# Suffix sums of a stick-breaking attention from rounded high and low parts made on GpSimd

### What is the reference?

```python
# stick_breaking_mixer, one block of 128 query rows; B = 1, 16 heads of 64, S = 256
z = einsum('bhtd,bhsd->bhts', q[q0:kend], k[:kend])           # float32
strict = s_idx < t_idx
log_keep = where(strict, log_sigmoid(-z), 0.0)                # minus the softplus of z
suffix = cumsum(log_keep, axis=3, reverse=True) - log_keep    # the sum that the change touches
weights = where(strict, exp(log_sigmoid(z) + suffix), 0.0)
outs.append(einsum('bhts,bhsd->bhtd', weights, v[:kend]))
```

### What was edited?

The softplus of each head is split by GpSimd: `sp_hi` is its copy rounded to the float32r type, and `sp_lo` the rest. The two constant matrices are copied once to float32r. TensorE then makes each suffix product twice, once per part, with float32r operands in place of one product in float32, and waits for GpSimd (`spl_ready`) in place of VectorE (`sp_ready`).

```diff
--- before.py
+++ after.py
@@ -288,7 +288,8 @@
         acum, toend, ea = B(TT, SSM_HEADS), B(SSM_HEADS), B(SSM_HEADS)
         negA = B(SSM_HEADS)
         ssy, rsy = B(8), B(8)
-        second_emb, first_emb = B(TT, D), B(TT, D)
+        second_emb = B(TT, D)
+        first_emb, first_r = B.twin(TT, D)
         emb = [first_emb, second_emb]
         pT = [cols(second_emb[:, 0, 0:512], 2), cols(second_emb[:, 1, 512:1024], 2)]
         state = hn[:, :, :].rearrange("p a b -> p (a b)")
@@ -314,6 +315,8 @@
         absz, expz, lnz, spz, wz = (K(2, 384) for _ in range(5))
         hss_b, hrs_b = K(TT, 8), K(TT, 8)
         o_b = hn
+        sp_hi, sp_lo = cols(first_r[:, 0, 0:768], 2), cols(first_r[:, 1, 0:768], 2)
+        suf_r = cols(first_r[:, 0, 768:1024], 2)
 
 
 
@@ -363,7 +366,7 @@
         zz_ps, ln_ready, sp_ready, suf_ps, we_ready, wm_ready, ob_ps, o_ready = map(sem, (
             "zz_ps", "ln_ready", "sp_ready", "suf_ps", "we_ready", "wm_ready", "ob_ps",
             "o_ready"))
-        out_stored, gate_ready = sem("out_stored"), sem("gate_ready")
+        out_stored, gate_ready, spl_ready = sem("out_stored"), sem("gate_ready"), sem("spl_ready")
         rs_ready, hss_ready, hrs_ready, hssb_ready, hrsb_ready, rsd_ready, rsy_ready = map(sem, (
             "rs_ready", "hss_ready", "hrs_ready", "hssb_ready", "hrsb_ready", "rsd_ready", "rsy_ready"))
 
@@ -1046,6 +1049,15 @@
             norm(3)
             norm(4)
             project(4, hss_b, hrs_b, hssb_ready, hrsb_ready)
+            for i, name in enumerate(("negones", "sufneg")):
+                pool.tensor_copy(suf_r[:, i, :], C(name))
+            for h in range(SB_HEADS):
+                pool.wait_ge(sp_ready, h + 1)
+                if h >= 2:
+                    pool.wait_ge(suf_ps, h - 1)
+                link(pool.tensor_copy(sp_hi[:, h % 2, :], spz[:, h % 2, :]))
+                pool.tensor_tensor(sp_lo[:, h % 2, :], spz[:, h % 2, :], sp_hi[:, h % 2, :].bitcast(F32),
+                                   ALU.subtract).then_inc(spl_ready, 1)
             norm(5)
 
         @block.vector
@@ -2067,12 +2079,15 @@
 
             def suffix(h):
 
-                pe.wait_ge(sp_ready, h + 1)
-                bank, sp_ = banks[h % 4], spz[:, h % 2, :]
-                pe.matmul(bank[:, 128:256], C("negones"), sp_[:, 256:384], start=False, stop=False,
-                          skip_group_check=True)
-                pe.matmul(bank[:, 0:384], C("sufneg"), sp_, start=False, stop=True, skip_group_check=True)\
-                  .then_inc(suf_ps, 1)
+                pe.wait_ge(spl_ready, h + 1)
+                bank, parts = banks[h % 4], (sp_hi[:, h % 2, :], sp_lo[:, h % 2, :])
+                for v in parts:
+                    pe.matmul(bank[:, 128:256], suf_r[:, 0, :], v[:, 256:384], start=False, stop=False,
+                              skip_group_check=True)
+                for v in parts:
+                    ins = pe.matmul(bank[:, 0:384], suf_r[:, 1, :], v, start=False, stop=v is parts[1],
+                                    skip_group_check=True)
+                ins.then_inc(suf_ps, 1)
 
             def outputs(h):
                 pe.wait_ge(we_ready, h + 1)
```

### Where does the old version spend its time?

One profiled execution on the slowest core, in us unless ns is written; L12 is line 12 of the kernel. 1 busy time (PEld: TensorE's weight loads), 2 busy tenths in 40 slices (PEclk: granted clock), 3 DMA queues, 4 the chain that ended last, 5 costly groups with the idle time before them and its releaser, 6 DMA issues.

```text
span 848.2 us, 11761 instructions
## 1 busy us (share of the span) xinstructions
PE 755.3 (89%) x4746; PEld 579.0 (68%) x4746; DVE 425.1 (50%) x734; ACT 341.7 (40%) x517; POOL 100.7 (12%) x118
## 2 busy tenths in 40 slices
PE   3999789799987876859999899889998999898997
PEld 2888568655543423439999788567886888577785
DVE  4665654621111011166778555474669655555563
ACT  5653652110000000046556555524556554856341
POOL 0224000000000000010000465520000404000000
PEclk9999999899999889979999999979999999998799
DMA  9967429679999999982446223113654555311001
GB/s 347 379 202 293 199 93 424 278 314 421 406 418 421 421 421 420 396 306 99 154 158 236 100 100 100 50 49 138 222 187 148 195 171 181 99 50 50 33 17 51
DMA packets 59782, 185.48 MB, mean 219 GB/s; under 512 B 4688, under 2 KB 5456, under 8 KB 48336
## 3 DMA queue, kind: packets, MB, share of 16 engines
q1 hardware_dynamic: 59296, 183.62, 57.2%
q10 hardware_dynamic: 432, 1.10, 0.3%
HBM read 183.66 MB, written 1.05 MB: 218 GB/s over the span
## 4 chain that ended last, share of the span: by engine, by line
PE 71%; DMA 10%; DVE 9%; ACT 5%; issue 2%; POOL 2%; SPq 1%; ACTq 0%; DVEq 0%; POOLq 0%
PE bank L1610 11%; PE bank L1612 11%; PE bank L1611 11%; PE bank L1784 5%; DMA x_residual<-in_w_down 3%; DMA ring<-in_w_gate 3%; DMA arena<-in_w_down 3%; PE bank L1758 3%; PE bank L1879 3%; PE bank L1880 3%; PE bank L1881 3%; PE bank L1826 3%; PE bank L1795 2%; PE bank L2048 2%; DVE ring_r L1076 2%
## 5 line engine op out<-in xcount | busy, mean ns | idle before, releaser
L1076 DVE TENSOR_TENSOR ring_r<-ring,ring_r 128x2048 fp32r<-128x2048 f32 x72 | 164.9, 2309 | 48.6 <-ACT ring_r L639 48.4
L1610 PE MATMUL bank<-ring_r 128*128 128x512 f32 x352 | 140.8, 400 | 18.8 <-DVE ring_r L1076 14.0
L639 ACT ACTIVATE ring_r<-ring 128x2048 fp32r<-128x2048 f32 x72 | 136.8, 1913 | 36.4 <-PE bank L1612 32.8
L1612 PE MATMUL bank<-ring_r,hT_r 128*128 128x512 f32 x352 | 138.9, 395 | 0.0
L1611 PE MATMUL bank<-ring_r 128*128 128x512 f32 x352 | 138.6, 394 | 0.0
L1610 PEld LDWEIGHTS bank<-ring_r 128*128 128x128 f32 x352 | 67.1, 191 | 33.2 <-DVE ring_r L1076 14.0
L1612 PEld LDWEIGHTS bank<-ring_r,hT_r 128*128 128x128 f32 x352 | 66.9, 190 | 14.4
L1611 PEld LDWEIGHTS bank<-ring_r 128*128 128x128 f32 x352 | 67.0, 190 | 13.3
L1784 PE MATMUL bank<-ring,arena 128*32 128x256 f32 x640 | 65.8, 395 | 9.0 <-DMA ring<-in_w_gate 9.0
L1338 DVE TENSOR_TENSOR wr<-bank,wr 128x256 f32<-128x256 f32 x8 | 3.4, 424 | 129.8 <-ACT wr L762 129.8
L1784 PE MATMUL bank<-arena 128*32 128x256 f32 x384 | 54.0, 434 | 6.4 <-DMA arena<-in_w_gate 6.4
(11 more groups left out here) (280 smaller groups left out, 1343.0 us busy)
## 6 DMA issues: line engine op xcount, KB each, us to landing
ring<-in_w_up SPq DMA_DIRECT2D x28, 1024.0 KB, 23.9
arena<-in_w_gate SPq DMA_DIRECT2D x20, 1024.0 KB, 21.4
ring<-in_m_in SPq DMA_DIRECT2D x20, 1024.0 KB, 7.4
arena<-in_w_down SPq DMA_DIRECT2D x16, 1024.0 KB, 22.8
ring<-in_w_in SPq DMA_DIRECT2D x12, 1024.0 KB, 12.5
ring<-in_w_gate SPq DMA_DIRECT2D x12, 1024.0 KB, 15.4
ring<-in_m_out SPq DMA_DIRECT2D x8, 1024.0 KB, 5.0
ring<-in_ple_gate SPq DMA_DIRECT2D x8, 1024.0 KB, 5.1
```

The source lines that it names most:

```text
L639: act.activation(w_hi(h, of), ring[:, of.slot(of.split[h]), :], ACT.Copy).then_inc(w_hi_ready, 1)
L1076: dve.tensor_tensor(ring_r[:, slot, :], ring[:, slot, :], w_hi(h, of).bitcast(F32), ALU.subtract)\
L1610: pe.matmul(banks[bank0 + t][:, :], a, wh[:, k, :], start=kt == 0, stop=False)
L1612: ins = pe.matmul(banks[bank0 + t][:, :], b, wh[:, k, :], start=False, stop=kt == n_kt - 1)
```

### How fast was the old version?

| what | value |
|---|---|
| time, median of 3 runs (lowest to highest) | 845.75 us (845.72 to 850.2) |
| the profiled execution's own time, and its span | 849.97 us, 848.2 us |
| PE, DVE, ACT, POOL busy over the span | 89%, 50%, 40%, 12% |
| POOL busy between 722 and 797 us | 0.00 us |
| L2072, float32 128x128, 2 passes a head | 32 records, median 274 ns |
| L2074, float32 128x384, 2 passes a head | 32 records, median 488 ns |
| PE idle for L1525 ahead of L2072 | 5.9 us in 3 places (726, 739 and 779 us) |
| period of a head between 750 and 773 us | 3.91 us, PE busy all the time |
| granted TensorE clock, 750 to 774 us | 1.00 |
| granted TensorE clock, 742 to 750 us and 782 to 790 us | 0.74 and 0.50 |

### What was expected?

TensorE was taken to bound most heads; +6.0 us of exposed GpSimd latency and -5.0 us of product savings gave +1 us, plus a little for half clock: 847.5 us predicted, between 843 and 852 us.

### Faster or slower?

Change in run time: +1.2%.

| what | before | after |
|---|---|---|
| time, median (lowest to highest), 4 runs each | 847.98 us (845.72 to 854.66) | 858.72 us (855.16 to 862.39) |
| ratio, 95% interval | | 1.0117 (1.0079 to 1.0156) |
| the profiled execution's own time, and its span | 849.97 us, 848.2 us | 862.39 us, 860.6 us |
| mean granted clock of the profiled execution | 0.950 | 0.933 |
| PE busy / idle ahead of the suffix product, in waits | 755.3 us / 5.9 us | 763.3 us / 12.6 us |

The change made the kernel slower by 1.17%, about 10 us. Until the first softplus of the stick-breaking attention (725.2 us before, 725.0 us after) the two profiled executions stand together, so the difference arises behind it. From there to the end they take 848.2 - 725.2 = 123.0 us before, at a mean granted clock of 0.90, and 860.6 - 725.0 = 135.6 us after, at 0.82.

The account below looks back on a forecast made before the run.

Parts of the forecast that it names:

- A head saves 0.32 us of TensorE at full clock, because the suffix sums take 0.55 us in place of 0.87: Suffix sums on TensorE: two float32r products each of 128 and 384 columns save 0.32 us a head, about 0.6 at half clock.
- GpSimd's latency is hidden in most heads and exposed at heads 0, 3, 12 and 14: Ahead of the suffix products: softplus is ready some 3 us early in most heads; at these four TensorE already waits for it.
- 1.5 us at each of them: GpSimd's split at heads 0, 3, 12, 14: subtraction about 0.8 us, copy 0.5, handovers 0.2; +6.0 us over four places.
- The sum is +1 us: Whole kernel: +6.0 us of exposed GpSimd latency against -5.0 us of product savings that no other wait swallows.
- The longer idle times may lengthen the stretches of half clock; I add a little for that: TensorE's clock: longer idle times may lengthen half-clock stretches, costing a head over 1 us each; only a little was added.
- The price of a head: Heads run by TensorE at half clock: each was claimed to cost over 1 us.
- The strongest way to the other side: GpSimd's pair and the last heads: under 1 us and full clock give about 842 us; over 0.5% faster had chance 0.07.

### Why was the prediction wrong?

The change made the kernel 1.17% slower (858.72 us against 847.98 us); the prediction was 847.5 us, no clear difference, between 843 and 852 us. The main cause is TensorE's granted clock. TensorE waits longer with nothing to do, 12.6 us ahead of the suffix products in place of 6.1, and it ran at half clock (1.2 in place of 2.4 GHz) for long stretches behind these waits. The number that shows it: with the same GpSimd latency in place but TensorE multiplying unused constants ahead of those waits, the changed kernel took 844.79 us (ratio to before 0.9973), about 12 us less, at a mean granted clock of 0.960 in place of 0.940. With the waits filled in this way in both kernels (filled waits, for short), the change and the kernel before are the same within their intervals (0.9973 and 0.9962): the 1.2% between them shrinks to 0.1%. The profiled executions say the same of the stretch from the first softplus to the end: 123.0 us before and 135.6 us after, and 119.8 and 120.4 us with filled waits.

Point by point:

- *A head saves 0.32 us of TensorE at full clock, because the suffix sums take 0.55 us in place of 0.87.* Nearly right, 0.30 us, and partly by luck: the two products of 128 columns took 0.17 us in place of 0.22, the two of 384 columns 0.40 us in place of 0.32, and the misses cancel in the 0.57 us. The period of a head went from 3.91 to 3.62 us.
- *GpSimd's latency is hidden in most heads and exposed at heads 0, 3, 12 and 14.* Right in the places: the trace has four waits for GpSimd, at just these heads.
- *1.5 us at each of them.* A little small: the copy took 0.50 us as put down, the subtraction 1.01 us in place of 0.8, together with the handovers about 1.66 us. The waits ahead of the suffix products rose from 6.1 us in sum to 12.6 us, by 6.5 us where the prediction had 6.0; not evenly, but by 1.6, 2.0, 2.0 and 1.0 us at the four heads. On the page "GPSIMD Engine Reference" (3.1, Elementwise — side-by-side cycle accounting) the Trainium skill puts such a two-input operation at about 2.6 cycles of 1.2 GHz an element, an estimate of 0.83 us for 384 elements without what an instruction costs to start; the measured 1.01 us decides.
- *The sum is +1 us.* With the measured sizes and the same heads it would be 6.5 - 10 x 0.30 - 3 x 0.60 = +1.7 us. Such a sum holds only while the clock stays what it was: between the two kernels with filled waits the measured ratios differ by 0.1%, some 1 us.
- *The longer idle times may lengthen the stretches of half clock; I add a little for that.* This is the step that failed. The mechanism was named and priced at under 1 us; it was worth 8 to 9 us of the 10. The profiled executions have 24.0 us of half-clock slices before and 50.0 us after, from the first softplus to the end. The price of a head, put at over 1 us, was low as well: a head at half clock takes 6.67 us in place of 3.62, 3.05 us more. The kernel before had shown the price already: 7 and 14 us of half clock behind its two waits of 2.7 us, at heads 3 and 12.
- *The strongest way to the other side: GpSimd's pair takes under 1 us, and the last heads see the full clock again.* Neither came: the pair took 1.5 us, and from 790 to 806 us, over the last heads, the granted clock was 0.50.

Taken apart, the two halves of the change do not add up as the arithmetic has it. The latency alone, with float32 products, cost 1.49% (858.75 us against 847.48 us, 11.3 us) where four times 1.66 us add up to 6.6 us. With the waits filled in both, it cost 0.5% (ratios 1.0015 and 0.9962), some 4.5 us. The float32r products alone, without the latency, gained nothing (ratio 1.0002) though each head was 0.3 us shorter. With the waits filled in both they gained 0.3% (0.993 and 0.9962), which is not clear of the noise. So without filling the saving was given back in clock: 45.1 us of clock lost against 40.9 us in the mean of the runs.

What stays open is why the products cost clock. With latency or without, filled or not, the kernel with float32r products had the lower mean clock (0.940 and 0.945; 0.947 and 0.952; 0.955 and 0.960; 0.960 and 0.962). These differences are small beside those between single runs of one kernel (0.951 to 0.967 in the changed kernel with filled waits). They may come from shorter work for the same waits, or from the kind of product; no run separates the two. Nor does idleness alone order the runs: one execution of the kernel with the latency alone, with 20.6 us of idle TensorE behind the first softplus, had no more half clock (24.5 us) than the kernel before with 12.3 us (24.0 us). It was still 8.0 us longer over that stretch, from the waits themselves.

The Trainium skill, on "TensorE: Matmul & The Clock Gate" (What's actually happening), has the clock at half as the default state, which activity releases. The traces agree that a filled wait keeps it up: 1.00 from 734 to 758 us in the changed kernel with filled waits. They agree less on the release: in the changed kernel TensorE was busy for 8.00 of 8.00 us from 750 to 758 us and the granted clock stayed at 0.50.

### What carries over to other kernels?

On a path where TensorE is the bound, an added latency in front of it has two prices: the wait itself, and the half clock behind it, which can be larger and can last long after the wait is over. Look in the profile before for stretches of low granted clock that follow existing waits, and price a change that lengthens those waits by them; a sum of durations at full clock leaves this out. To tell the two prices apart, fill the wait with products nobody needs: if the time comes down although the latency stays, it was the clock. Fill the same waits in the kernel before as well, and compare filled with filled: the filling alone sped that kernel up by 0.4%.

### What did the runs show of the hardware?

- Filling waits with useless work made even the kernel before 0.4% faster (846.33 us against 850.08 us).
- Half clock can hold while TensorE is busy without a gap in the profile: in the changed kernel it was busy for 8.00 us of the 8 us from 750 to 758 us, at a granted clock of 0.50.
- VectorE and GpSimd took longer at some operations that ran side by side. VectorE's masking of the softplus takes 0.42 us as a rule, and in the changed kernel 1.16 us at head 1, beside GpSimd's subtraction for head 0. In the changed kernel with filled waits one of GpSimd's subtractions, elsewhere 1.01 us, took 3.14 us beside a VectorE subtraction of 2048 columns, which took its usual 2.28 us:

```profile
775.50 3.14 POOL L1059 TENSOR_TENSOR arena_r<-arena,arena_r 128x384 fp32r<-128x384 f32 x1
775.50 2.28 DVE L1088 TENSOR_TENSOR ring_r<-ring,ring_r 128x2048 fp32r<-128x2048 f32 x1
```

The Trainium skill, "GPSIMD Engine Reference" (1, Specifications), names this contention for VectorE instructions with two SBUF inputs, and both of these have two; the traces agree, with one slow operation of each kind.
